# Waiting for a top-k step's result behind the dot instead of ahead of it

## What was changed

`link`, which marks an instruction to count up the chain's semaphore and then waits for that count, is cut in two: `mark` and `settle`. In the top-k, `step` now marks its instruction, runs what stands in `between`, and waits behind that.

```diff
     def link(self, ins):
+        self.mark(ins)
+        self.settle()
+
+    def mark(self, ins):
         ins.then_inc(self.sem, 1)
         self.k += 1
+
+    def settle(self):
         at = self.base + self.k
         self.eng.wait_ge(self.sem, at if self.i is None else self.i * self.per + at)
...
                 def step(ins):
-                    chain.link(ins)
-                    set_apart(dve)
+                    chain.mark(ins)
                     n = next(places)
                     if between and n in between:
                         between[n]()
+                    chain.settle()
+                    set_apart(dve)
```

## What the kernel has to compute

```python
sc = einsum('thpk,hpnk->thpn', q, peer_keys)              # 2 x 128 scores for a token and head
s_top, i_top = top_k(sc, 16)
cand = s_top[..., 0, :, None] + s_top[..., 1, None, :]    # 16 x 16 candidates
cand_idx = i_top[..., 0, :, None] * 128 + i_top[..., 1, None, :]
best_s, best_pos = top_k(cand.reshape(T, 8, 256), 16)
expert_idx = take_along_axis(cand_idx.reshape(T, 8, 256), best_pos, -1)
g = softmax(best_s)
a = gelu(einsum('td,tkd->tk', x, peer_u[expert_idx]))     # the dots: 128 for a token, 2048 long
out = einsum('tk,tkd->td', g * a, peer_v[expert_idx])
```

## Where the time went without the edit

| | |
|---|---|
| median of three runs | 2490.89 us (2490.71 to 2491.93) |
| the profiled execution, its own time | 2489.8 us |
| its span in the trace | 2487.9 us |
| busy: PE, VectorE (DVE), GpSimd (POOL) | 1769.2, 1678.8, 1011.9 us |
| dots: L1545, 256 of them | 584.7 us busy, 2291 ns each |
| idle time of VectorE just before dots | 47.2 us |
| row gathers: L1738, 256 of them | 597.9 us busy on POOL |

### Its profile

How to read it: one execution, slowest core, us unless ns; L and a number is a source line. 1 busy time by engine, 2 the same in 40 slices (tenths; PEclk the granted TensorE clock), 3 DMA queues, 4 the chain that set the end, 5 groups by cost and what they waited for, 6 DMA issues and landing times.

```text
span 2487.9 us, 28481 instructions
## 1 busy us (share of the span) xinstructions
PE 1769.2 (71%) x9808; PEld 1451.7 (58%) x9808; DVE 1678.8 (67%) x2299; ACT 792.8 (32%) x1339; POOL 1011.9 (41%) x559
## 2 busy tenths in 40 slices
PE   7999999999999999999700000012112699999996
PEld 5888999998889888888700000011112566666663
DVE  5444455554445555557899999999999866666666
ACT  4444444344444444455300010256347600000000
POOL 0000000000000000001388888888878078888884
PEclk9999999999999999999955555555555999999998
DMA  5444465556555555546999999999999299999997
GB/s 163 131 141 145 137 189 184 185 172 196 189 187 185 186 186 187 185 150 239 354 342 352 353 356 349 348 362 344 355 360 423 75 385 411 411 409 411 411 412 292
DMA packets 217046, 674.87 MB, mean 271 GB/s; under 512 B 18784, under 2 KB 68320, under 8 KB 183520
## 3 DMA queue, kind: packets, MB, share of 16 engines
q0 software_dynamic: 57488, 393.25, 41.4%
q1 hardware_dynamic: 159456, 280.32, 33.8%
HBM read 671.42 MB, written 2.10 MB: 271 GB/s over the span
## 4 chain that ended last, share of the span: by engine, by line
PE 45%; DVE 27%; issue 15%; POOL 8%; DMA 3%; ACT 1%; DVEq 0%; POOLq 0%; ACTq 0%; SPq 0%
PE ps L413 44%; DVE junk L1545 18%; POOL v_rows L1751 7%; DMA v_rows<-in_v_gathered,idx_all 2%; POOL u_rows L1738 1%; DVE ohs L1568 1%; DMA u_rows<-in_peer_u,idx_all 1%; ACT hi L835 1%; DVE lo L1209 0%; DVE oh_k L1524 0%; DVE ohv L1528 0%; DVE ohs L1565 0%; PE ps L498 0%; DVE ij_all L1532 0%; DVE h L1583 0%
## 5 line engine op out<-in xcount | busy, mean ns | idle before, releaser
L1209 DVE TENSOR_TENSOR lo<-raw,hi 128x1024 fp32r<-128x1024 f32 x368 | 448.7, 1225 | 490.1 <-ACT hi L835 488.7
L1738 POOL DMA_INDIRECT u_rows<-in_peer_u,idx_all x256 | 597.9, 2336 | 198.6 <-issue 107.6
L1545 DVE SCALAR_TENSOR_TENSOR junk<-u_rows,h 128x2048 bf16<-128x2048 f32 x256 | 584.7, 2291 | 47.2 <-DVE best L1514 3.5
L835 ACT ACTIVATE hi<-raw 128x1024 fp32r<-128x1024 f32 x376 | 397.6, 1060 | 567.9 <-PE ps L413 565.5
L413 PE MATMUL ps<-v_raw,wt 128*128 128x368 f32 x1536 | 475.4, 472 | 2.8 <-DMA v_raw<-in_peer_v 2.0
L1751 POOL DMA_INDIRECT v_rows<-in_v_gathered,idx_all x256 | 391.1, 1528 | 151.4 <-issue 78.2
L413 PE MATMUL ps<-xh,hi 128*128 128x256 f32 (+2 forms) x1536 | 440.6, 287 | 2.6 <-ACT qkv L835 1.3
L413 PE MATMUL ps<-xh,lo 128*128 128x256 f32 (+2 forms) x1536 | 435.6, 284 | 0.0
L413 PE MATMUL ps<-xl,hi 128*128 128x256 f32 (+2 forms) x1536 | 435.0, 283 | 0.0
L1583 DVE SCALAR_TENSOR_TENSOR h<-v_rows,coef_all,h 128x944 f32<-128x944 f32 x256 | 307.6, 1201 | 172.9 <-DMA v_rows<-in_v_gathered,idx_all 171.9
L413 PEld LDWEIGHTS ps<-v_raw,wt 128*128 128x128 f32 x1536 | 291.7, 190 | 186.1 <-DMA v_raw<-in_peer_v 2.8
(11 more groups left out here) (217 smaller groups left out, 2271.7 us busy)
## 6 DMA issues: line engine op xcount, KB each, us to landing
raw<-in_w_in SPq DMA_DIRECT2D x96, 1024.0 KB, 5.4
v_raw<-in_peer_v SPq DMA_DIRECT2D x128, 552.0 KB, 7.8
raw<-in_w_in SPq DMA_DIRECT2D x64, 256.0 KB, 3.2
raw<-in_w_in SPq DMA_DIRECT2D x32, 512.0 KB, 4.6
raw<-in_p_a SPq DMA_DIRECT2D x16, 1024.0 KB, 5.0
raw<-in_p_b SPq DMA_DIRECT2D x16, 1024.0 KB, 5.1
raw<-in_w_o SPq DMA_DIRECT2D x16, 1024.0 KB, 5.1
raw<-in_peer_wq SPq DMA_DIRECT2D x16, 1024.0 KB, 6.7
```

The source lines that it names most:

```text
L835: return nc.scalar.activation(o, i, f, **kw)
L1209: V.tensor_tensor(raw_lo[:, hh // 2, k4, :] if kept else lo[:, hh % SLOT_N, :, :], raw[:, hh // 2, k4, :], (kept_hi(hh) if kept else hi[:, ...
L1545: V.scalar_tensor_tensor(junk[:, n % 2, :], u_rows[k % (RING if u else HEAD_RING)][:, :], 1.0, h1[:, u // PH, :], ALU.mult, ALU.mult, accu ...
L1738: Q.indirect_dma_start(u_rows[slot][:, :], None, peer_u, bass.IndirectOffsetOnAxis(ap=idx_all[:, n:n + 1], axis=0)).then_inc(u_in[slot], 16)
```

## A guess before measuring

The prediction took VectorE to pace the expert stage, on the chain that sets the end: 2490.9 us less 58 us (195 places times 0.30 us) plus 10 us for the gathers gave 2443 us, range 2430 to 2472.

## Timing with the edit

Faster: a run takes 2.3% less time than it did.

The changed kernel takes 2433.98 us, median of four runs (2433.45 to 2435.11), beside 2491.41 us for the kernel before, now the median of four runs as well; the ratio is 0.977, 95% interval 0.9753 to 0.9787. That is 57.4 us less. The prediction was 2443 us, 2430 to 2472.

What follows compares the result with a forecast made beforehand.

Steps and rivals of the forecast that it cites:

- VectorE paces this stretch and a dot would save 0.30 us: Expert stage, dots alternating with top-k steps: VectorE sets the pace; 195 places times 0.30 us save 58 us.
- the 0.30 us is the latency of the step's result: Between top-k step and dot: the wait makes them start 0.38 us apart, against 0.08 us for a pair without.
- the gathers would hold part of it back, 10 us: GpSimd's expert-row gathers: 351 GB/s now, 387 GB/s needed, capacity near that demand; 10 us taken off the gain.
- the last dots would feel it: Last 32 dots, living on buffers filled ahead: they would find fewer buffers filled; part of the 10 us taken off.
- its slower case: Gathers held at 362 GB/s, the fastest slice with top-k: a unit needs 46.4 us, gain some 20 us, 2471 us.

## Review

### Why the prediction was right, and what it did not see

The main cause of the 57.4 us (2491.41 to 2433.98 us) is that 195 dots no longer stand behind a wait that is passed late, the one for the result of the top-k step just issued, and the two sequencer instructions that came with it. In the stretch where dots and top-k alternate, VectorE paced the kernel before: 571.5 us of 616.3 busy, the rest nearly all gaps of 0.21 us ahead of dots. After, it is busy for 552.7 of 554.1 us.

**That VectorE paces this stretch and a dot would save 0.30 us: right.** The prediction set 195 places times 0.30 us, 58 us; the stretch gave 62.2 us, 0.32 us for each. With a second semaphore increment put behind the wait of the kernel before, each place took 0.10 us longer and the 195 of them 20.0 us (the kernel 2514.85 us, beside 2495.76 us), which bears out the pacing from the other side. The page after seems to say otherwise: its chain of the work that ended last gives GpSimd's gathers ("POOL u_rows L1745") 15% of the span, where it gave the dots ("DVE junk L1545") 18% before. That chain is followed back from the last dots, which did wait for rows. In the stretch itself no dot waited for one, and by the landing times in the trace every row of units 1 to 13 lay ready at least 5.3 us before its dot.

**That the 0.30 us is the latency of the step's result: only in part.** The prediction took the whole gap for the wait. With the wait alone put back ahead of the dot and the increment of the shared flag (`set_apart`) left behind it, a place took 0.20 us from step to dot, where it took 0.38 us before the change and 0.09 us after; that stretch took 580.4 us. So the wait by itself was worth 26.3 us of the 62.2 us. The other 35.9 us, 0.18 us for each place, went with the two sequencer instructions between the wait and the dot, the increment and the dot's own wait for an earlier dot, which had long been satisfied; with the wait put back alone, neither of them ran in that place. One more increment there cost 20.0 us, 0.10 us for each place, so 35.9 us is about the price of two such instructions and not of the increment alone; how it splits between the two was not tested. The increment is not dear by itself: put between step and dot with the wait moved away, it left the time at 2431.97 us, no slower than the change. After the late wait the instructions are worked off one behind another while VectorE has nothing in work, and the chain of waits shows 0.02 us of the increment and 0.07 to 0.09 us of "issue" to the next one. Without that wait they are worked off while a dot runs: in the changed kernel's trace an increment ran at 1306.39 us and a dot's own wait at 1306.53 us, and a dot was in work from 1306.26 to 1308.54 us. All four arrangements fit this: no late wait, 0.09 us from step to dot and a stretch of 554 us; a late wait with no instruction behind it, 0.20 and 580 us; with two, 0.38 and 616 us; with three, 0.49 and 636 us. The prediction came out right since it read the price from start to start of two real pairs, one with all of this and one without; what the gap consists of did not enter the sum.

The Trainium skill, "VectorE: DVE Perf Modes", section "The DRAIN you can't avoid", reports that eight chained copies on VectorE took no longer with a semaphore after each than with one after the last. The Trainium skill, on the same page, section "Rules for kernel authors", gives the rule to cut the count of operations and not of semaphores. By that rule the change, which keeps the count of operations, would have been worth nothing; here a wait with what came with it cost 0.30 us at each place, and the measurement decides. The Trainium skill, "Perfetto Trace Analysis", section "Per-instruction lifecycle: what the profiler-reported window actually captures", says of a sequencer's instruction that the profile shows its execution alone, and neither its wait nor the time until its update is seen. The trace agrees: an increment shows 0.02 us, and one more of them behind the late wait cost 0.10 us.

**That the gathers would hold part of it back, 10 us: too much.** The gathers sped up with VectorE, from 352 to 389 GB/s, and VectorE waited for rows for 6.6 us between 1200 and 1870 us, none of it in the stretch with top-k. The last dots, which have no top-k beside them and live on rows gathered ahead, took 80.9 us in place of 76.0, 4.9 us lost; their waits for rows rose from 1.3 to 4.8 us. So the prediction was right that the last dots would feel it, and too high in the price. With dots of half the length in the changed kernel the gathers ran at 420 GB/s beside the top-k and the kernel took 2393.85 us, so the ceiling of 362 GB/s that the prediction gave to its slower case was only VectorE's pace, read as a limit. A DMA share of 0.96 said as little: it was 0.99 at 389 GB/s and 1.01 at 420.

**What it did not have.** Ahead of the stretch 2.4 us were gained (not tested; the first two top-ks have their inner waits moved as well). Behind it 2.5 us were lost between the last dot and the second expert matrix. The first 20 us of this, before and after (columns: stretch, length, busy time of PE, PEld, DVE, ACT, POOL with instructions in brackets, granted clock, DMA share, GB/s):

```profile
1933.90:1953.90 20.00, 15.07 (x88) 12.73 (x88) 13.97 (x47) 10.93 (x36) 2.03 (x2) 0.87 0.35 110
```

```profile
1874.10:1894.10 20.00, 16.42 (x73) 13.65 (x74) 11.88 (x38) 7.53 (x24) 2.34 (x2) 0.67 0.35 110
```

The granted clock of TensorE rose later from its lower level (0.5, 1.2 GHz) to its upper one (1.0, 2.4 GHz): 5.1 us behind the last dot before, 9.8 us behind it after. TensorE had been busy for 15.0 us beside the last dots in both kernels. In the kernel with the increment put between step and dot and the wait left behind the dot, the dots run at the same pace, and the same 20 us show 0.87 again:

```profile
1872.70:1892.70 20.00, 15.10 (x88) 12.76 (x89) 13.97 (x45) 10.96 (x36) 2.03 (x2) 0.87 0.32 107
```

With the wait put back ahead of the dot they show 0.67, as in the changed kernel. So the late rise goes with neither place of the wait, as far as one profiled execution of each kernel can show it; its cause stays open. In sum the prediction's 48 us of gain were 58 less 10; measured in the spans are 62.2 + 2.4 - 4.9 - 2.5 - 1.0 = 56.3 us (the last term lies in the rest of the span).

### What to carry to other kernels

Where an engine that paces a stage alternates two chains of work, mark the end of a step, issue the independent work, and wait only ahead of the next step: the price of a wait is read as the start-to-start distance of a pair with it against one without. Look at what stands behind the wait, too: increments and waits that are long satisfied cost nothing here unless they stood behind a wait that was passed late, and then each added some 0.1 us. A rate or a busy share of a queue is no ceiling as long as another engine sets the pace; the stretch in which that engine is not held up shows what the queue can do.

### What was not expected of the hardware

An increment of a semaphore on VectorE's own sequencer, 0.02 us in the trace, cost 0.10 us of time behind a wait that was passed late (195 more of them: 2495.76 to 2514.85 us) and nothing measurable without one (2431.97 us, beside 2433.98 us). And an operation of 0.15 us put between a step and the wait for it left the dot where it was (0.70 us from step to dot, 0.69 us without): the time of this wait could be filled with work.
